# Context feed-forward: the high and low halves of the activations as one operand of 512 columns

### Which function is being tuned?

```python
def macaron_ffn(x, mod3, norm_pre, norm_post, w_gate, w_up, w_down):
    h = modulate(rms_norm(x, norm_pre), mod3[:, 0], mod3[:, 1])
    y = (jax.nn.silu(h @ w_gate) * (h @ w_up)) @ w_down
    return x + MACARON_WEIGHT * mod3[:, 2][:, None, :] * rms_norm(y, norm_post)
...
        x = macaron_ffn(x, mod[:, 0:3], *ffn1)
        ctx = macaron_ffn(ctx, mod_ctx[:, 0:3], *ffn1)
```

### Which lines change?

For f = 1 alone, the high and low halves of the activation lie side by side and are one moving operand of 512 columns: one matmul with the high weights gives high x high in columns 0 to 255 of the PSUM bank and high x low in columns 256 to 511; a second, of 256 columns, adds low x high to the first half. The two halves of the bank have then to be summed: ScalarE copies the second half out (`half`), VectorE adds the first (`both`), and silu or the product follow on that sum; down tiles are summed in the same way (`y0`, `y0c`, `y1`). The reads of every such tile but the last stand behind the `begin` of the next chunk instead of ahead of it.

```diff
--- before.py
+++ after.py
@@ -386,15 +386,21 @@
                     continue
                 if jj > 1 or len(first) == 2:
                     t = F.fm("fg", jj, key, ver, N, f=f, conv=conv)
-                    F.step("evac", t=t)
+                    read(F, f, t)
                 t = F.fm("fu", jj, key, ver, N, f=f, conv=conv)
-                F.step("evac", t=t)
+                read(F, f, t)
             for m in range(8):
                 t = F.fm("fd", m, key, ("hl", f, g), N, nk=11, f=f, g=g, conv=conv)
-                F.step("evac", t=t)
+                read(F, f if m + 4 * g < 11 else None, t)
                 if g == 1:
-                    F.step("nadd", nid=norm, i=m)
+                    F.step("nadd", nid=norm, i=m) if f != 1 or m == 7 else F.next.append(do("nadd", nid=norm, i=m))
         return F
+
+    def read(F, f, t):
+        if f == 1:
+            F.next.append(do("evac", t=t))
+        else:
+            F.step("evac", t=t)
 
     ada = [do("ada", x=x) for x in range(len(JOBS))]
     norm = prenorm(0)
...
@@ -1170,7 +1186,8 @@
     r = Region(R0)
     CX = r.get([128, 8, LC])
     RC = r.top
-    HC, LW = r.get([128, 8, LC], F32R), r.get([128, 8, LC], F32R)
+    HCL = r.get([128, 2, 8, LC], F32R)
+    HC, LW = HCL[:, 0, :, :], HCL[:, 1, :, :]
     yx = r.get([128, 8, L])
     R1 = r.top
     RF = -(-R1 // 2048) * 2048
@@ -1498,8 +1515,13 @@
                 if k == "mm":
                     rows = t.get("M", 128)
                     q = rows * st["q"]
-                    p = three(b[0:rows, 0:N], (wh[:, q:q + rows], wl[:, q:q + rows]), (hi[:, x, 0:N], lo[:, x, 0:N]),
-                              st["first"], st["last"])
+                    if t.get("f") == 1:
+                        both = hh[:, x, :] if t["name"] == "fd" else HCL[:, :, x, :]
+                        pe.matmul(b[:, :], wh[:, q:q + 128], both, start=st["first"], stop=False)
+                        p = pe.matmul(b[:, 0:N], wl[:, q:q + 128], hi[:, x, 0:N], start=False, stop=st["last"])
+                    else:
+                        p = three(b[0:rows, 0:N], (wh[:, q:q + rows], wl[:, q:q + rows]), (hi[:, x, 0:N], lo[:, x, 0:N]),
+                                  st["first"], st["last"])
                 elif k == "mt":
                     q, a, o = N * st["q"], 128 * t["tb"], N * (t["tb"] % 2)
                     p = three(b[:, o:o + N], (hi[:, x, a:a + 128], lo[:, x, a:a + 128]), (wh[:, q:q + N], wl[:, q:q + N]),
@@ -1868,7 +1890,7 @@
                 name, i, l = t["name"], t["i"], t.get("l")
                 b, N = PB[t["bank"]], t["N"]
                 if name not in ("br", "wo2"):
-                    if name != "fu" or t["conv"] is not None:
+                    if name != "fu" or t["conv"] is not None or t["f"] == 1:
                         if name != "fd" or (t["g"] == 0 and t["conv"] is None):
                             at.wait_ge(*n(*t["full"]))
                 if name in ("fg", "fu"):
@@ -1894,9 +1916,16 @@
                         if cv is not None:
                             at.wait_ge(*n("tapv", f, i, 0))
                             act.activation(q[:, 0:N], q[:, 0:N], ACT.Silu).then_inc(up("silu", f, i), 1)
+                        elif f == 1:
+                            act.activation(q[:, 0:N], b[:, N:2 * N], ACT.Copy).then_inc(up("half", i, 0), 1)
+                            at.wait_ge(*n("both", i, 0))
+                            act.activation(q[:, 0:N], q[:, 0:N], ACT.Silu).then_inc(up("silu", f, i), 1)
                         else:
                             act.activation(q[:, 0:N], b[:, 0:N], ACT.Silu).then_inc(up("silu", f, i), 1)
                     else:
+                        if f == 1:
+                            at.wait_ge(*(n("hl", f, i - 3) if i >= 3 else n("hl", 0, 21)))
+                            act.activation(q[:, 0:N], b[:, N:2 * N], ACT.Copy).then_inc(up("half", i, 1), 1)
                         at.wait_ge(*n("fm", f, i))
                         act.activation(hh[:, i % 11, 0:N], q[:, 0:N], ACT.Copy).then_inc(up("hh", f, i), 1)
                 elif name == "fd":
@@ -1904,8 +1933,8 @@
                         f = t["f"]
                         if f in (1, 2):
                             at.wait_ge(*n("anq", {1: 0, 2: 2}[f], 7))
-                        act.activation(yc[:, i, :] if f == 1 else yx[:, i, :], b[:, 0:N], ACT.Copy).then_inc(
-                            up("y0", f, i), 1)
+                        act.activation(yc[:, i, :] if f == 1 else yx[:, i, :], b[:, N:2 * N] if f == 1 else b[:, 0:N],
+                                       ACT.Copy).then_inc(up("y0", f, i), 1)
                 elif name in ("xb", "cx"):
                     x = i if name == "xb" else 14 + i
                     if name == "xb" and i >= 8:
@@ -2314,10 +2343,17 @@
                                                      ALU.add))
                         dve.scalar_tensor_tensor(q[:, 2:N], b[:, 0:N - 2], pv("cw2", ch), q[:, 2:N], ALU.mult,
                                                  ALU.add).then_inc(up("tapv", f, i, half), 1)
+                    if f == 1:
+                        half = 0 if name == "fg" else 1
+                        at.wait_ge(*n("half", i, half))
+                        dve.tensor_tensor(q[:, 0:N], b[:, 0:N], q[:, 0:N], ALU.add).then_inc(up("both", i, half), 1)
                     if name == "fu":
                         g = Q[i % 2]
                         at.wait_ge(*n("silu", f, i))
-                        if cv is None:
+                        if f == 1:
+                            at.wait_ge(*n("both", i, 1))
+                            dve.tensor_tensor(q[:, 0:N], q[:, 0:N], g[:, 0:N], ALU.mult).then_inc(up("fm", f, i), 1)
+                        elif cv is None:
                             at.wait_ge(*n(*t["full"]))
                             dve.tensor_tensor(q[:, 0:N], b[:, 0:N], g[:, 0:N], ALU.mult).then_inc(up("fm", f, i), 1)
                         else:
@@ -2325,7 +2361,8 @@
                             dve.tensor_tensor(q[:, 0:N], q[:, 0:N], g[:, 0:N], ALU.mult).then_inc(up("fm", f, i), 1)
                         at.wait_ge(*n("fm", f, i))
                         at.wait_ge(*n("hh", f, i))
-                        dve.tensor_tensor(hl[:, i % 11, 0:N], q[:, 0:N], hh[:, i % 11, 0:N].bitcast(F32),
+                        low_half = hh[:, i % 11, N:2 * N] if f == 1 else hl[:, i % 11, 0:N]
+                        dve.tensor_tensor(low_half, q[:, 0:N], hh[:, i % 11, 0:N].bitcast(F32),
                                           ALU.subtract).then_inc(up("hl", f, i), 1)
                 elif name == "fd":
                     f = t["f"]
@@ -2334,8 +2371,18 @@
                         if t["g"] == 1:
                             at.wait_ge(*n("into", f, 0, i))
                         dve.tensor_tensor(X[:, i, :], X[:, i, :], b[:, 0:N], ALU.add).then_inc(up("into", f, t["g"], i), 1)
+                    elif f == 1:
+                        y = yc[:, i, :]
+                        if t["g"] == 0:
+                            at.wait_ge(*n("y0", f, i))
+                            dve.tensor_tensor(y, y, b[:, 0:N], ALU.add).then_inc(up("y0c", f, i), 1)
+                        else:
+                            at.wait_ge(*n("y0c", f, i))
+                            at.wait_ge(*n(*t["full"]))
+                            own(dve.tensor_tensor(y, y, b[:, N:2 * N], ALU.add))
+                            dve.tensor_tensor(y, y, b[:, 0:N], ALU.add).then_inc(up("y1", f, i), 1)
                     elif t["g"] == 1:
-                        y = yc[:, i, :] if f == 1 else yx[:, i, :]
+                        y = yx[:, i, :]
                         at.wait_ge(*n("y0", f, i))
                         at.wait_ge(*n(*t["full"]))
                         dve.tensor_tensor(y, y, b[:, 0:N], ALU.add).then_inc(up("y1", f, i), 1)
```

More of the change, by code:

```diff
@@ L680 @@
     "act_ret": ("ra1", "rs2", "rl1", "rl2"), "act_yh": ("nfh", "yh"), "act_mg": ("mgh",),
-    "dve_lo": ("lov",), "dve_tap": ("tapv",), "dve_fm": ("fm",), "dve_hl": ("hl",), "dve_y": ("y1", "into"),
+    "act_half": ("half",), "dve_both": ("both",), "dve_y0": ("y0c",), "dve_lo": ("lov",), "dve_tap": ("tapv",), "dve_fm": ("fm",), "dve_hl": ("hl",), "dve_y": ("y1", "into"),
     "dve_square": ("sqa",), "dve_preq": ("pnq",), "dve_pre": ("pnv",), "dve_addq": ("anq",), "dve_add": ("anv",),
@@ L760, in number @@
                     t["freed"] = ("tapv", t["f"], i, 0)
+                elif t["f"] == 1:
+                    t["freed"] = ("both", i, 0)
+                    mark("half", i, 0)
+                    mark(*t["freed"])
                 else:
@@ L768, in number @@
                     t["freed"] = ("tapv", t["f"], i, 1)
+                elif t["f"] == 1:
+                    t["freed"] = ("both", i, 1)
+                    mark("half", i, 1)
+                    mark(*t["freed"])
                 else:
@@ L777, in number @@
                 else:
```

(4 more changed lines are left out.)

### What does the profiler show before the change?

How to read it: one execution, slowest core, us unless ns; L and a number is a source line. 1 busy time by engine, 2 the same in 40 slices (tenths; PEclk the granted TensorE clock), 3 DMA queues, 4 the chain that set the end, 5 groups by cost and what they waited for, 6 DMA issues and landing times.

```text
span 3470.9 us, 43889 instructions
## 1 busy us (share of the span) xinstructions
PE 3389.2 (98%) x16880; PEld 2722.6 (78%) x16880; DVE 1669.8 (48%) x3080; ACT 1417.4 (41%) x2397; POOL 1201.3 (35%) x538
## 2 busy tenths in 40 slices
PE   7999999998999999999999999999999999999998
PEld 5888899886688887777776888887877776788887
DVE  7978566656520015755552343232865562344142
ACT  3222455654432224354443344343354453344242
POOL 1555200000044443334333444444434333434443
PEclk9999999999999999999999999999999999999999
DMA  7666355221122323223222222323323222223332
GB/s 305 195 209 224 123 187 174 87 91 49 49 86 91 105 88 101 90 69 95 82 92 73 85 91 93 102 88 115 100 74 92 80 75 91 86 85 94 100 96 87
DMA packets 117712, 373.23 MB, mean 108 GB/s; under 512 B 15360, under 2 KB 16256, under 8 KB 117120
## 3 DMA queue, kind: packets, MB, share of 16 engines
q1 hardware_dynamic: 115024, 364.74, 32.7%
q10 hardware_dynamic: 2480, 5.68, 0.5%
HBM read 356.73 MB, written 2.10 MB: 103 GB/s over the span
## 4 chain that ended last, share of the span: by engine, by line
PE 85%; DVE 7%; ACT 3%; issue 2%; DMA 2%; POOL 1%; SPq 1%; ACTq 0%; DVEq 0%; POOLq 0%
PE ps L1486 25%; PE ps L1488 25%; PE ps L1487 25%; DVE b L2408 2%; PE ps L1756 2%; PE ps L1773 1%; PE ps L1738 1%; PE ps L1529 1%; PE ps L1733 1%; ACT b L1837 1%; PE ps L1546 1%; PE ps L1797 1%; PE ps L1808 1%; DMA b<-b 1%; DVE b L2278 1%
## 5 line engine op out<-in xcount | busy, mean ns | idle before, releaser
L2775 POOL TENSOR_TENSOR b<-b,b 128x1024 fp32r<-128x1024 f32 (+1 forms) x494 | 1137.6, 2303 | 2206.4 <-ACT b L1837 2203.5
L1486 PE MATMUL ps<-b,b 128*128 128x512 f32 (+1 forms) x4688 | 1771.7, 378 | 28.6 <-DVE b L2267 6.0
L1488 PE MATMUL ps<-b,b 128*128 128x512 f32 (+1 forms) x4688 | 1736.4, 370 | 0.0
L1487 PE MATMUL ps<-b,b 128*128 128x512 f32 (+1 forms) x4688 | 1735.5, 370 | 0.0
L1486 PEld LDWEIGHTS ps<-b,b 128*128 128x128 f32 x4688 | 885.7, 189 | 218.1 <-issue 53.6
L1488 PEld LDWEIGHTS ps<-b,b 128*128 128x128 f32 x4688 | 885.7, 189 | 153.5
L1487 PEld LDWEIGHTS ps<-b,b 128*128 128x128 f32 x4688 | 886.8, 189 | 149.5 <-issue 5.5
L1837 ACT ACTIVATE b<-b 128x1024 fp32r<-128x1024 f32 (+1 forms) x618 | 603.4, 978 | 320.6 <-PE ps L1488 311.8
L2408 DVE CUSTOM_DVE_ANT_0 b<-b,b,b 128x1024 bf16<-128x1024 f32 x108 | 220.6, 2043 | 20.8 <-DMA b<-in_ada 11.5
L1901 ACT ACTIVATE b<-b 128x512 fp32r<-128x512 f32 (+1 forms) x110 | 64.8, 589 | 383.5 <-DVE b L2322 280.9
L2313 DVE SCALAR_TENSOR_TENSOR b<-ps,b,b 128x511 f32<-128x511 f32 x88 | 66.0, 750 | 248.7 <-ACT b L1891 248.7
(11 more groups left out here) (239 smaller groups left out, 2381.6 us busy)
## 6 DMA issues: line engine op xcount, KB each, us to landing
b<-in_w SPq DMA_DIRECT2D x454, 512.0 KB, 3.4
b<-in_ada SPq DMA_DIRECT2D x86, 512.0 KB, 5.0
b<-in_w SPq DMA_DIRECT2D x80, 384.0 KB, 3.1
b<-in_w SPq DMA_DIRECT2D x80, 320.0 KB, 2.9
b<-b SPq DMA_DIRECT2D x160, 64.0 KB, 2.0
b<-in_const SPq DMA_DIRECT2D x24, 256.0 KB, 3.8
b<-in_x SPq DMA_DIRECT2D x2, 1024.0 KB, 11.5
out<-b SPq DMA_DIRECT2D x8, 256.0 KB, 2.0
```

The costliest lines, as they stand in the source:

```text
L1486: pe.matmul(out, a[0], b[0], start=first, stop=False, **kw)
L1487: pe.matmul(out, a[0], b[1], start=False, stop=False, **kw)
L1488: return pe.matmul(out, a[1], b[0], start=False, stop=last, **kw)
L2775: then(pool.tensor_tensor(wlo[j % NS][:, 0:nk * w], raw[j % NR][:, 0:nk * w], whi[j % NS][:, 0:nk * w].bitcast(F32), ALU.subtract), "lop", j)
```

### What were the times without the change?

| | us |
|---|---|
| median of 3 runs | 3469.36 (3463.18 to 3472.15) |
| profiled execution, its own time | 3472.25 |
| its span | 3470.9 |
| TensorE busy in the span | 3389.2 (98%) |
| VectorE busy | 1669.8 (48%) |
| ScalarE busy | 1417.4 (41%) |
| context feed-forward, first to last matmul, about | 401.4 to 598.4 |
| TensorE waiting in it for line 2278 (the low half of weights) | 3.3 |

### What was predicted before the run?

TensorE bound the context feed-forward before; after the change the ScalarE and VectorE loop would. Stalls 20 - 6 + 4 = 18 us, less 6.5 us saved on TensorE, gave about 12 us slower: 3481 us, range 3461 to 3496.

### Faster or slower?

Run time went up by 0.99%.

The changed kernel takes 3501.96 us (median of 4, 3501.31 to 3507.49) against 3469.69 us before: 1.0099 times as long, 95% interval 1.0087 to 1.0111. It is 32 us slower, beyond the forecast range.

A forecast was written before the change was run, and what follows sets the result against it.

The forecast's parts named there:

- The loop: Context feed-forward, gate and up tiles: ScalarE and VectorE passes round one pair take 6.45 us, against TensorE's 5.55.
- 20 us of lateness: Context feed-forward: each of the 22 gate and up pairs comes 0.9 us late, 20 us in all.
- The term of the norms: Context feed-forward: norms woven into the ScalarE and VectorE queues add some 4 us of stalls.
- The slack: Two buffered weight chunks hide about 3 us of lateness, twice, before each group of eleven pairs: 6 us off the stalls.
- TensorE's saving: Context feed-forward: steps fall from 0.359 to 0.347 us, so 528 steps give back about 6.5 us, all on the path.
- The forecast sum: Whole kernel: stalls of 18 us less TensorE's 6.5 us, about 12 us slower.

### Why was the prediction wrong?

**The main cause.** ScalarE and VectorE work in order and hand each pair of gate and up tiles back and forth: high half of the weights, low half, sum, silu, high, low, sum, product, rounding. Since the sum of the two halves of a bank stands on VectorE behind the low half, and ScalarE waits for it ahead of its next high half, the two engines hardly overlap, and a pair takes 6.52 us or more where TensorE needs 5.6. With the same passes in another order, the sum and the product ahead of the next split, the kernel took 3469.8 us instead of 3502.0; with the sum left out, 3469.6. So it is the place of the sum and the product in the two queues that costs the 32 us, not the added work, the wide matmul (3469.6 us with it and without the sum) or the late reads (3470.7 us with them alone; with the wide matmul and early reads 3513.4).

**The loop was right.** I had added up the passes of both engines round this cycle and forecast 6.45 us for a pair. It measured 6.52 us in four pairs of the changed kernel, and in eight of the ten distances of the second group once its norm steps were moved out. I forecast 20 us of lateness from it over the 22 pairs, against 20 x (6.52 - 5.6) = 18.4 us over the 20 distances from one rounding to the next inside the two groups.

**The term of the norms was mis-sized: 4 us forecast, 15 measured.** No row stood behind the 4 us. The 20 distances sum to 145.4 us, and 20 x 6.52 is 130.4; the 15 us between them come from norm steps and the table loads among them, less two shorter pairs at the ends of the groups (5.4 and 6.3 us). Pairs with squares took 7.04 us, those with a step of the norm ahead of the mixer 7.0 to 8.8, and the two with a table load 9.2 and 10.1. What a step costs hangs on its place in the cycle, not on its length alone. An addition of the residual, 0.74 and 0.69 us on VectorE, left a pair at 6.52 us where it stood behind the sum of the gate tile, in VectorE's idle time of 1.4 us; it made 7.36 behind the remainder, where VectorE is idle only 0.46 us; and it made 7.90 between low half and sum, where it stood with the reads put back ahead. With the norms moved among the down tiles the pairs of the second group fell to 6.52 us, but the kernel stayed at 3502.5 us, because the down tiles, each with its own copy, sum and squares, then waited for the low halves instead (10.6 us there).

**The slack was mis-sized: 6 us forecast to be hidden, some 2 seen.** I had counted on the two weight chunks buffered ahead of TensorE to hide 3 us of lateness in each group. The lateness of the cycle was 18.4 + 15.0 = 33.4 us. The 372 steps from the start of each group to the wait that ends it took 167.0 us, and 135.9 us with the sum and the product ahead of the next split: 31.1 us came out. Two chunks of buffer let TensorE run on at first, but at the end of each group a down tile needs the remainder of the last pair, and the lateness is collected there: 6.4 us in two waits, of 2.9 and 3.8 us beyond the pitch. A buffer delays a loop that is too slow; it pays only what nobody has to wait for at the end.

**The clock was not in the sum: 5.2 us.** Behind three of the longer waits TensorE's granted clock was 0.50, that is 1.2 GHz, and 17 steps took 0.64 instead of 0.35 us. A wait can thus cost more than its length. The Trainium skill, "TensorE: Matmul & The Clock Gate", Part 1, says that "the default state is throttled, and activity releases the throttle"; the stretches at 0.50 behind waits agree. Two of the three stretches, 3.1 of the 5.2 us, lie among the gate and up tiles, where the cycle sets the pace; how much they add there, and how much they only take the place of waiting, these runs do not separate. One wait of the same size, 2.9 us in the first group, had no slow stretch behind it, but had one with the norms moved; with the reads put back ahead, waits of 2.0 and 2.1 us had one and one of 2.8 us had none. So the length of a wait alone does not tell whether it costs the clock.

**TensorE's saving was too large.** Two matmuls in place of three bring a step from 0.359 to 0.347 us, which gave 6.5 us over the 528 steps. In stretches a step took 0.353, and where nothing else stood in the way, with the sum left out or put ahead, the stage shrank by 2.4 and 2.6 us. The time of the kernel shows neither: the ratios are 1.0002 and 0.9999, each to within 0.001, which is 3.5 us. Why there are two pitches is not known.

**The account.** Waits + 26.1 us, half clock + 5.2, first matmuls behind waits and steps at the slower pitch + 5.6, 528 steps at the fast pitch - 6.9: 30.0, the 30.0 by which the stage grew. The forecast sum was + 12: the direction and the loop held; of what was missed the norms are the largest part (11 us more than forecast), then the clock (up to 5.2) and the slack (4). These three overlap, as slow steps inside the cycle can take the place of waiting, so they are not to be added up.

### What carries over to other kernels?

Where two in-order engines hand a tile back and forth, walk once round the cycle of waits and add up its passes, with everything else that stands in those queues; compare that with the limiting engine's time for the same tile, not each engine's busy share (VectorE was busy 75% and ScalarE 48% of 430 to 470 us after the change, and TensorE still waited). For each further step in those queues, look where in the cycle it lands: the same 1.4 us of additions cost a pair nothing, 0.84 or 1.38 us. If the cycle is longer, first try another order of the same passes: put what only needs the finished tile ahead of long work for later tiles, and what needs the other engine's answer behind it. The buffers here did not cure such a cycle, they put its lateness off to the end of the group, and moving a pass to an engine that shares a path with one in the cycle can make it worse (the low halves on GpSimd: 3524 us instead of 3502).

### What did the runs show of the hardware?

- VectorE passes over two SBUF operands of 128x512 took 2.40 and 2.75 us while GpSimd ran its own pass of 2.35 us, and 0.74 and 0.69 us without; the sum, 128x256 with one operand in PSUM, took 0.42 us in both cases.
- A matmul of 512 columns with new weights takes 0.227 us from start to start, and one of 256 columns 0.120; two of 256 cost 0.013 us more than one of 512. In other stretches of the same kernel the two together take 0.353 us instead of 0.347.
- After waits of 2.1 us (with the sum left out), 2.6, 2.8 and 3.8 us (the changed kernel) beyond the pitch, TensorE ran 5 to 7 steps at 1.2 GHz; after one of 2.9 us it did not in the changed kernel, and did with the norms moved.
